# A hybrid decoder block on eight cores: the attention's projections, gates and masks placed between attention units instead of ahead of each head

### What does this kernel compute?

```python
h = rmsnorm(x, attn_norm_g[l])
proj = h @ w_in[l]
hq, hf, hi, hg, aq, ak, av, gl = jnp.split(proj, IN_SPLITS, axis=-1)
y_hg = hgrn2_mix(hq, hf, hi, hg, lb_all[l], hg_out_norm_g[l]) @ w_branch_hg[l]
qh = rmsnorm(aq.reshape(B, S, AT_HEADS, AT_DH), q_norm_g[l]).transpose(0, 2, 1, 3)
kh = rmsnorm(ak.reshape(B, S, AT_HEADS, AT_DH), k_norm_g[l]).transpose(0, 2, 1, 3)
att = moba_attention(qh, kh, vh, rel_bias_table)
...
# in moba_attention, for each query: the mean key of each block of 256 keys gates it
kmean = jnp.mean(kb.astype(f32), axis=3)
gate = jnp.einsum('bhqd,bhnd->bhqn', qc.astype(f32), kmean)
gate = jnp.where(jnp.arange(NB) < cur, gate, -jnp.inf)
_, sel = lax.top_k(gate, topk)          # the 3 past blocks that it attends to, beside its own
```

### What does the change do?

- A head's jobs are no longer a row. Each has a place between the units (`AFTER0` for head 0, `AFTER` for the others), counted from the head's first unit; places below 0 lie among the units of the head before. The list of units runs through all heads without a break.
- Gates, selection and masks are done slot by slot ("g" and "m" items) for the slots 2 to 7, with two mask tiles in turn; they and the sums of squares ("s") are now users of the ring.
- K and Q jobs write to bank 4 alone; the next one waits until VectorE has written the one before. The attention's output has one bank, 3, and its product is begun one unit later at a slot's start.
- K and Q are normalised 3 items after their job (1 before that for the sums); before it was 2.
- The table spreads all items, norm tiles too, by cost over all 64 steps.
- `PVLAG` is 4 and not 5, the mask buffer holds 4 chunks and not 6; the attention tile `att_tm`, `v_tm` and `rs_t` lose a buffer or share one; the six P tiles get space of their own.
- At the start the weights Wf and Wk are loaded ahead of the constants, and the x tiles 6 and 7 wait for Wk.

```diff
+SUMLAG = 1
+KNLAG = 3
 NSLOT = 20
-NORM_STEPS = 4
-PVLAG = 5
-NCHUNK = 6
+PVLAG = 4
+NCHUNK = 4
...
-    gm = rs3[0][:, 0:256].rearrange("p (i n) -> p i n", i=16)
-    top8 = rs3[1][:, 0:128].rearrange("p (i n) -> p i n", i=16)
-    m0 = ar.alloc([128, 16, 16], BF16)
-    kmf = ar.alloc([128, 16], F32)
+    gm = ar.alloc([128, 2, 16], F32)
+    top8 = ar.alloc([128, 2, 8], F32)
+    m0 = ar.alloc([128, 2, 16], BF16)
...
-    att_tm = ar.two([128, 2, 128], BF16)
+    att_tm = ar.alloc([128, 2, 128], BF16)
...
-    v_tm = ar.two([128, 4, 128], BF16)
+    v_tm = ar.alloc([128, 4, 128], BF16)
...
-    rs_t = ar.alloc([128, 256], F32)
+    rs_t = L1_t[:, 0:256]
...
+    AFTER = {("q", 2): -25, ("q", 0): -21, ("q", 1): -17, ("k", 0): -13, ("k", 1): -11, ("v", 0): -9, ("k", 2): -8,
+             ("v", 1): -6, ("k", 3): -4, ("g", 2): -4, ("m", 2): -2, ("v", 2): -2, ("g", 3): 0, ("m", 3): 2,
+             ("k", 4): 2, ("v", 3): 5, ("g", 4): 7, ("q", 3): 8, ("m", 4): 9, ("k", 5): 11, ("v", 4): 14,
+             ("g", 5): 16, ("m", 5): 18, ("k", 6): 22, ("v", 5): 25, ("g", 6): 27, ("k", 7): 29, ("m", 6): 29,
+             ("v", 6): 34, ("g", 7): 36, ("m", 7): 38, ("v", 7): 42}
...
+    for h_ in range(H):
+        for n_, ((kind, i_), p_) in enumerate((AFTER0 if h_ == 0 else AFTER).items()):
+            placed.append((72 * h_ + p_, n_, kind, h_, i_))
+    placed.sort()
+    ITEMS = [("n", 0, t_) for t_ in range(4 + LAG)]
...
+    for u_ in range(-20, NUNIT + PVLAG + 4):
+        if u_ >= 0:
+            ITEMS.append(("u", u_ // 72, u_))
+        for _, _, kind, h_, i_ in [e_ for e_ in placed if e_[0] == u_]:
+            while h_ == 0 and kind in "kqv" and tiles < (8 * i_ + 8 if kind == "q" else 4 * i_ + 4) + LAG:
+                ITEMS.append(("n", 0, tiles))
+                tiles += 1
+            ITEMS.append((kind, h_, i_))
...
+    PEND = [-1] * SUMLAG + IS_KQ
+    PEND2 = [-1] * KNLAG + IS_KQ
...
+        slots = 64 * NSLOT
+        total = sum(JOB_COST[i[0]] for i in ITEMS[done:]) + 64 * sum(H_COST)
...
+        us = [u - PVLAG - 1, u - PVLAG]
+        return [v for v in us if 0 <= v < NUNIT and (v == us[0]) == (v in STARTS)]
...
+                if k0 == "s":
+                    pe.wait_ge(S["kq_ln"], i0 + 1)
...
+                elif k0 == "g":
+                    pe.wait_ge(S["g_gm"], i0 + 1)
+                elif k0 == "m":
+                    pe.wait_ge(S["g_mT"], i0 + 1)
...
+        def k_job(h, i):
+            n = KQ_AT[("k", h, i)]
+            if n >= 1:
+                pe.wait_ge(S["kq_out"], n)
...
+                mm = pe.matmul(PS[4][:], Wk[:, kt, :], hT[:, kt, i * 512:(i + 1) * 512], start=(kt == 0), stop=(kt == 7))
...
+            bank = ring("s", n)
             pe.wait_ge(S["kq_sq"], n + 1)
-            if q < 2:
-                if h > 0:
-                    pe.wait_ge(S["a_tm"], 8 * h - 1 + q)
-            else:
-                pe.wait_ge(S["kq_ln"], n - 1)
-            pe.matmul(PS[3 + n % 2][:], ones_bf[:], sq3[n % 2], start=True, stop=True).then_inc(S["kq_ones"], 1)
-
-        def v_job(h, x):
-            G = JOBS[x][1]
-            bank = ring("v", 20 * h + x)
+            pe.matmul(PS[bank][:], ones_bf[:], sq3[n % 2], start=True, stop=True).then_inc(S["kq_ones"], 1)
...
+        def gate(h, s_):
+            bank = ring("g", 6 * h + s_ - 2)
+            pe.wait_ge(S["km"], 8 * h + s_ + 1)
+            pe.wait_ge(S["kq_out"], KQ_AT[("q", h, s_ // 2)] + 1)
...
+            if n == 0:
+                pe.wait_ge(S["kq_out"], max(KQ_AT[("k", h, s_)], KQ_AT[("q", h, s_ // 2)]) + 1)
...
-            O = PS[3 + s_ % 2]
-            if n == 0 and s_ >= 2:
-                pe.wait_ge(S["a_tm"], gs - 1)
-            if ui == 2:
-                pe.wait_ge(S["g_mT"], 2 * h + 1)
+            O = PS[3]
+            if n == 0:
+                pe.wait_ge(S["v_out"], gs + 1)
+                if gs >= 1:
+                    pe.wait_ge(S["a_tm"], gs)
...
-            dve.scalar_tensor_tensor(out=dst, in0=PS[RB[(kind, 20 * h + x)]][:], scalar=gcol, in1=rs3[n % 2],
+            dve.scalar_tensor_tensor(out=dst, in0=PS[4][:], scalar=gcol, in1=rs3[n % 2],
...
+                    evac(EVAC_AT[x])
+                if 0 <= x - 2 < NUNIT and (x - 2) % 72 in MASK_AT:
+                    mask_mul(x - 2)
...
     def pool_main(pool):
+        pool.dma_start(out=Wf, in_=w_cols(C_HF, 0)).then_inc(S["wf_in"], 16)
+        pool.dma_start(out=Wk, in_=w_cols(C_AK, 0)).then_inc(S["wk_in"], 16)
...
+        sp.wait_ge(S["wk_in"], 16)
+        for ti in range(6, 8):
+            x_tile(ti)
```

More of the change, by code:

```diff
@@ L189, in build_program @@
     mask_in = ar.alloc([128, NCHUNK, 2, 256], BF16)
[L190 to L196, removed]
+    mask_out = ar.two([128, 256], BF16)
+    sq3 = ar.two([128, 512], BF16)
+    rs3 = ar.two([128, 512], F32)
+    PT = [ar.alloc([128, 512], BF16) for _ in range(6)]
     w_off = ar.off
@@ L300, in build_program @@
     NSTEP = 64 + T_OH // NSLOT
[L302 to L318, removed]
-    def item_table():
[L322 to L331, removed]
+    def item_table():
+        table = []
+        done, spent = 4 + LAG, 0.0
+        slots = 64 * NSLOT
+        total = sum(JOB_COST[i[0]] for i in ITEMS[done:]) + 64 * sum(H_COST)
+        for x in range(NSLOT * NSTEP):
             spent += H_COST[x % NSLOT]
-            while done < len(ITEMS) and spent + 0.5 * JOB_COST[ITEMS[done][1]] <= total * (x + 1) / slots:
-                spent += JOB_COST[ITEMS[done][1]]
+            while done < len(ITEMS) and spent + 0.5 * JOB_COST[ITEMS[done][0]] <= total * (x + 1) / slots:
+                spent += JOB_COST[ITEMS[done][0]]
                 done += 1
@@ L362, in build_program @@
         elif kind == "u":
[L363 removed]
+            if x_ < NUNIT:
+                users.append(("u", x_))
             if x_ in TR_AT:
[L365 to L372 removed]
+                users.append(("tr", TR_AT[x_]))
+        elif kind == "v":
+            users.append(("v", 8 * h_ + x_))
+        elif kind in "gm":
+            users.append((kind, 6 * h_ + x_ - 2))
+        if pend >= 0:
+            users.append(("s", pend))
     RB = {u_: i_ % 3 for i_, u_ in enumerate(users)}
@@ L426, in norm_tr @@
             t.then_inc(S["n_tr"], 1)
[L428 to L443, removed]
+        def k_job(h, i):
+            n = KQ_AT[("k", h, i)]
+            if n >= 1:
+                pe.wait_ge(S["kq_out"], n)
+            if i == 0:
+                pe.wait_ge(S["wk_in"], 16 * (h + 1))
+            if h == 0:
+                pe.wait_ge(S["n_hT"], 4 * i + 4)
+            for kt in range(8):
+                mm = pe.matmul(PS[4][:], Wk[:, kt, :], hT[:, kt, i * 512:(i + 1) * 512], start=(kt == 0), stop=(kt == 7))
+            mm.then_inc(S["kq_mm"], 1)
@@ L444, in kq_job, with q_job @@
+        def q_job(h, i):
+            n = KQ_AT[("q", h, i)]
+            if n >= 1:
+                pe.wait_ge(S["kq_out"], n)
+            pe.wait_ge(S["wq_in"], 16 * (h + 1))
+            if h == 0:
+                pe.wait_ge(S["n_hT"], 8 * i + 8)
+            for kt in range(8):
+                mm = pe.matmul(ps2(4), Wq[:, kt, :], own512(kt, i), start=(kt == 0), stop=(kt == 7))
             mm.then_inc(S["kq_mm"], 1)
         def sums(n):
-            h, q = n // 12, n % 12
+            bank = ring("s", n)
@@ L459, in v_job @@
+        def v_job(h, G):
+            bank = ring("v", 8 * h + G)
             if G == 0:
                 pe.wait_ge(S["wv_in"], 16 * (h + 1))
+            if h == 0:
+                pe.wait_ge(S["n_hT"], 4 * G + 4)
             for i in range(4):
@@ L466, in v_job, with mask_tr, qk @@
             mm.then_inc(S["v_mm"], 1)
[L468 to L471, removed]
-            mm.then_inc(S["g_mm"], 1)
-        def masks(h, half):
-            bank = 4 if half == 0 else ring("mt", h)
-            pe.wait_ge(S["g_m0"], 2 * h + half + 1)
-            for i in range(8):
-                mm = pe.transpose(out=psb(bank)[0:16, i * 128:(i + 1) * 128], in_=m0[:, 8 * half + i, :],
+        def gate(h, s_):
+            bank = ring("g", 6 * h + s_ - 2)
+            pe.wait_ge(S["km"], 8 * h + s_ + 1)
+            pe.wait_ge(S["kq_out"], KQ_AT[("q", h, s_ // 2)] + 1)
+            for i in range(2):
+                mm = pe.matmul(PS[bank][:, i * 16:i * 16 + 2 * s_ + 2], QT[:, (2 * s_ + i) * 128:(2 * s_ + i + 1) * 128],
+                               kmT[:, 0:2 * s_ + 2], start=True, stop=True)
+            mm.then_inc(S["g_mm"], 1)
+        def mask_tr(h, s_):
+            bank = ring("m", 6 * h + s_ - 2)
+            pe.wait_ge(S["g_m0"], 6 * h + s_ - 1)
+            for i in range(2):
+                mm = pe.transpose(out=psb(bank)[0:2 * s_ + 2, i * 128:(i + 1) * 128], in_=m0[:, i, 0:2 * s_ + 2],
                                   identity=ident[:])
             mm.then_inc(S["g_mtr"], 1)
-        def qk(h, ui):
-            s_, n = UNITS[ui]
-            u = 72 * h + ui
+        def qk(h, u):
+            s_, n = UNITS[u % 72]
```

(92 more changed lines are left out.)

331 lines of the change are left out of this document (148 added, 183 removed), and 4 rows, old and new, of the table AFTER0.

### What did one profiled run look like?

How to read it: one execution, slowest core, us unless ns; L and a number is a source line. 1 busy time by engine, 2 the same in 40 slices (tenths; PEclk the granted TensorE clock), 3 DMA queues, 4 the chain that set the end, 5 groups by cost and what they waited for, 6 DMA issues and landing times.

```text
span 2056.4 us, 45324 instructions; the slowest of 8 cores (2036.8 to 2056.4 us)
## 1 busy us (share of the span) xinstructions
PE 1825.2 (89%) x15456; PEld 1157.6 (56%) x15456; DVE 1114.9 (54%) x2604; ACT 1022.7 (50%) x1996; POOL 465.5 (23%) x661
## 2 busy tenths in 40 slices
PE   2768888888888898888888888899999999999999
PEld 1446757757657667667667567444444444444444
DVE  2566767756767767768668578222236334444111
ACT  3776767766767767768668578211125111111000
POOL 3332312312212322322222223223331111110000
PEclk9889999999999999999999999899999999999999
DMA  9312403303403312323223123434449378430333
GB/s 205 114 62 50 70 2 59 61 1 59 60 1 65 55 15 64 43 28 65 28 35 67 19 39 71 71 35 41 42 99 271 38 90 98 42 39 4 103 113 102
DMA packets 199741, 129.66 MB, mean 63 GB/s; under 512 B 143872, under 2 KB 181856, under 8 KB 199520
## 3 DMA queue, kind: packets, MB, share of 16 engines
q0 software_dynamic: 143984, 42.48, 20.5%
q1 hardware_dynamic: 55536, 84.30, 14.4%
HBM read 152.19 MB, written 17.02 MB: 82 GB/s over the span
## 4 chain that ended last, share of the span: by engine, by line
PE 64%; DVE 10%; issue 10%; ACT 9%; DMA 5%; POOL 1%; DVEq 0%; ACTq 0%; SPq 0%; POOLq 0%
PE ps L1346 7%; PE ps L1351 7%; PE ps L1370 7%; PE ps L588 4%; PE ps L437 4%; PE ps L464 4%; PE ps L526 3%; PE ps L1169 3%; PE ps L1173 3%; PE ps L1182 3%; PE ps L1177 3%; PE ps L636 2%; PE ps L443 2%; ACT arena L712 2%; PE ps L492 2%
## 5 line engine op out<-in xcount | busy, mean ns | idle before, releaser
L712 ACT ACTIVATE arena<-ps 128x512 bf16<-128x512 f32 (+1 forms) x560 | 310.3, 594 | 95.9 <-PE ps L500 73.2
L526 PE MATMUL ps<-arena 128*128 128x129 bf16 x2240 | 220.8, 223 | 8.7 <-DVE arena L860 8.2
L860 DVE TENSOR_TENSOR arena<-arena 128x512 bf16<-128x512 bf16 x480 | 206.1, 453 | 28.5 <-ACT arena L712 20.9
L1048 POOL TENSOR_SCALAR arena<-arena 128x128 bf16<-128x128 f32 x256 | 112.5, 455 | 401.4 <-DVE arena L935 342.5
L492 PE MATMUL ps<-arena 128*128 128x256 bf16 x576 | 157.2, 273 | 39.4 <-ACT arena L712 18.0
L526 PEld LDWEIGHTS ps<-arena 128*128 128x128 bf16 x2240 | 168.3, 99 | 28.5 <-issue 13.6
L1380 ACT ACTIVATE arena<-ps 128x512 f32<-128x512 f32 x88 | 52.4, 597 | 248.9 <-PE ps L1346 248.9
L1346 PE MATMUL ps<-hT,arena 128*128 128x512 bf16 x704 | 168.0, 382 | 3.3 <-DVE ohgT L1391 3.3
L1351 PE MATMUL ps<-hT,arena 128*128 128x512 bf16 x704 | 167.5, 381 | 0.0
L588 PE MATMUL ps<-hT,arena 128*128 128x512 bf16 x512 | 150.5, 398 | 18.6 <-DMA arena<-w_in 17.7
L437 PE MATMUL ps<-hT,arena 128*128 128x512 bf16 x512 | 128.4, 396 | 24.3 <-ACT hT L698 14.3
(11 more groups left out here) (188 smaller groups left out, 3552.6 us busy)
## 6 DMA issues: line engine op xcount, KB each, us to landing
arena<-mask_d SPq DMA_DIRECT2D x240, 128.0 KB, 3.3
arena<-w_in POOLq DMA_DIRECT2D x72, 256.0 KB, 7.2
attT<-x_seq SPq DMA_DIRECT2D x16, 512.0 KB, 4.8
ohgT<-x_seq SPq DMA_DIRECT2D x16, 512.0 KB, 4.4
hT<-x_seq SPq DMA_DIRECT2D x16, 512.0 KB, 9.9
out<-hT SPq DMA_DIRECT2D x16, 512.0 KB, 8.6
hT<-out SPq DMA_DIRECT2D x32, 256.0 KB, 2.7
out<-hT SPq DMA_DIRECT2D x32, 256.0 KB, 2.0
```

The source lines that it names most:

```text
L526: mm = pe.matmul(O[:, qi * 130:qi * 130 + 129], P[:, c:c + 128], Vaug[:, 2 * n + r_, 0:129], start=(n == 0 and r_ == 0 and qi == 0), stop= ...
L712: act.activation(out=PT[u % 6][:, 0:w], in_=PS[RB[("u", u)]][:, 0:w], func=AF.Exp).then_inc(S["a_exp"], 1)
L860: dve.tensor_tensor(out=P, in0=P, in1=mask_in[:, c % NCHUNK, i % 2, :].unsqueeze(1).broadcast_to([128, 2, 256]), op=ALU.mult).then_inc(S[" ...
```

### What were the times without the change?

| before | us |
|---|---|
| time, median of 3 runs | 2054.62 (2049.41 to 2054.69) |
| the profiled execution, its time | 2057.92 |
| span of its slowest core (core 0) | 2056.4 |
| spans of the 8 cores | 2036.8 to 2056.4 |
| busy over the span: PE / DVE / ACT / POOL | 1825.2 (89%) / 1114.9 (54%) / 1022.7 (50%) / 465.5 (23%) |
| mean granted TensorE clock of core 0 | 0.973 |

### Did it help?

The edit cost 2.9% of the run time.

The changed kernel takes 2115.35 us (median of 4 runs) and the kernel before 2054.65 us: 60.7 us more, a ratio of 1.0293, 95% interval 1.0259 to 1.0327. One run of the changed kernel and some of later kernels, in which the cores of a die ran slower at a lower granted clock, are left out of the ratios but not of the medians; without that run the changed kernel's median is 2113.88 us.

The account below looks back on a forecast made before the run. The prediction took TensorE to bound the first stage: 2054.6 - 40 (start) - 30 (job rows) + 13 (output bank) + 10 to 20 (ring) is about 2010 us, and some 8 us from the clock gives 2002; range 1960 to 2040.

Parts of the forecast that it names:

- The premise: First stage: TensorE is the bound, busy 46.58 of 50 us where units run without jobs; only its idle time counts.
- The start: 40 us saved: First 200 us: loading Wf first and spreading norm tiles fills TensorE's waits for Wf, K's normalisation and a norm tile; 40 us.
- The 8 us that the clock was to give: Start: the granted clock's recovery may give some 8 us more, taking about 2010 us to 2002.
- The job rows: 30 us saved: Q jobs' 19.1 us wait for normalisation, with K, V and gate jobs waiting for the same line, hidden; 30 us saved.
- two or more units: Job rows: bank 4 and two or more units between jobs hide the normalisation chain; part of the 30 us.
- 13 us for the output bank: Attention output: each of 64 slots waits 0.2 us for the one bank's evacuation; 13 us added.
- 10 to 20 us for the ring: Ring banks: sums, gates and masks take some 200 from the scores, at 0.05 to 0.1 us each; 10 to 20 us added.
- The strongest way to the other side: Ring users released by late VectorE hold up scores 0.5 us each, 100 us in all; about 2085 us; chance of slower 0.11.

### Why was the prediction wrong?

The forecast was 2002 us and faster; the kernel takes 2115.35.

**The premise: TensorE is the bound, it is fullest where units run without jobs, so only its idle time at the start and in the job rows counts.** This step failed, first in what it read. The stretch of the kernel before in which TensorE is busy 46.58 of 50 us (250 to 300 us) is a head's row of jobs. The first three lines are of this stretch: six K jobs (L437), four V jobs (L464) and the scores of 6 units (L492). The last is a stretch of units without jobs (columns: TensorE, weight load, VectorE, ScalarE, GpSimd, granted clock, DMA share, GB/s):

```profile
L437 PE MATMUL ps<-hT,arena 128*128 128x512 bf16 x48 | 11.3, 379 | 0.0
L464 PE MATMUL ps<-arena,hT 128*128 128x128 bf16 x128 | 7.8, 219 | 0.0
L492 PE MATMUL ps<-arena 128*128 128x256 bf16 x6 | 1.8, 297 | 0.0
...
350.00:400.00 50.00, 43.33 (x521) 36.20 (x519) 42.16 (x113) 39.33 (x83) 17.34 (x22) 0.97 0.42 73
```

So TensorE was no fuller among units than in the row of jobs, and VectorE was nearly as busy as it (42.16 against 43.33 us); in the row of jobs VectorE had room (30.34 of 50 us).

The premise failed too in taking TensorE's waits as time to be won one by one. In the first stage TensorE, ScalarE and VectorE each follow one program order with both streams in it, and none is full: before, from the ninth recurrence group to the last, TensorE is busy 911 of 1039 us, VectorE 737 and ScalarE 727. What counts is which engine comes late to the next hand-over. When the product of a slot was begun one unit later, TensorE's 15.0 us of waiting for the one output bank fell to 0.7, other waits for VectorE grew by 14 us, and the time stayed at 2115.07 us. Over the whole of that part the change gave TensorE 24.7 us more idle time, and 14.4 us more busy time for as many matmuls, a term that the forecast put at nothing.

**The term that was missing: VectorE's work.** The forecast priced no operation of VectorE. Selecting slot by slot and scaling block means job by job raise the gate and mask operations from 192 to 360, and their time with the idle time ahead of them from 49.1 to 97.0 us. This is the main cause that was shown, and it is half of the loss: with these operations cut to one comparison a slot (the selection left out) and one reduction a K job, the changed kernel fell by 30.0 us to 2085.36, while the kernel before with its selection left out stayed at 2054.70 us. There the selection runs while TensorE has V jobs that wait for nothing of it; among units it stands ahead of masks, evacuations and the recurrence. The cut takes away 64.7 us of VectorE, more than the 47.9 us that were added, so it prices these operations where they now stand and not the added ones alone. Leaving out the scaling of the block means alone, one operation a K job, gave 15 to 17 us.

**The start: 40 us saved.** Nothing was saved; 15 of the 51.8 us that the first stage lost lie there. Wf's 17.7 us are gone, but TensorE now waits 11.5 us for another weight (Whq), and 37.0 us for norm tiles where it waited 31.3 for a norm tile and a ring bank. Up to 200 us it was busy 121.6 us before and 119.3 after. The forecast took waits for one weight and one tile as removable, where the DMA engines are 99% busy in the first 50 us in both kernels; ScalarE's waits for tiles of the input rose from 9.9 to 18.1 us (first 262 us), which fits that what is loaded later is waited for instead. The 8 us that the clock was to give did not come either: the granted clock was 0.92 over the first 247 us before and 0.87 over the first 262 us after. No run changed the start alone, so how its 15 us divide is open.

**The job rows: 30 us saved.** The waits for the normalised K and Q fell by less, from 45.6 us (Q jobs 19.1, K jobs 10.0, gates 7.8, output transposes 4.6, V jobs 4.1) to 25.8 (K 18.2, Q 7.6), and the sums of squares, which never waited before, wait 23.3 us. The step that failed is that "two or more units" hide the chain from a job to its normalised K or Q: an item was taken for longer than it is. TensorE's order of time in the changed kernel, two units and then a K job (L456) with its sum (L473):

```profile
603.43 0.27 PE L515 MATMUL ps<-arena 128*128 128x256 bf16 x1
603.53 0.27 PE L523 MATMUL ps<-arena 128*128 128x256 bf16 x1
603.64 0.39 PE L550 MATMUL ps<-arena 128*128 128x129 bf16 x4
603.88 0.27 PE L515 MATMUL ps<-arena 128*128 128x256 bf16 x1
...
607.72 1.89 PE L456 MATMUL ps<-hT,arena 128*128 128x512 bf16 x8
609.45 0.39 PE L627 MATMUL ps<-arena 128*128 128x128 bf16 x4
609.67 0.19 PE L493 MATMUL ps<-arena 128*128 128x6 bf16 x2
610.45 0.38 PE L473 MATMUL ps<-arena,ones_bf 128*128 128x512 bf16 x1 [0.58 <-ACT arena L738]
```

From one score matmul (L515) to the next unit's is 0.45 us, less than the 0.60 us of one square on ScalarE; between this K job and its sum stand only four matmuls of the recurrence and a gate (L493). Before, the next item was another job, which holds TensorE for 1.7 to 1.8 us. The whole chain (square 0.60, sum 0.38, logarithm 0.61 and exponential 0.63 on ScalarE, normalisation 0.75 on VectorE) is 3.0 us without any wait, by the times of its steps in this trace. But the lags could not simply be made longer: with the sums one item later the kernel took 2163.5 us, since VectorE then stood 85.5 us and not 30.0 for the chain; with sums and normalisation both later, 2129 us; with the sums at once, 2214.9 us.

**The new waits: 13 us for the output bank, 10 to 20 us for the ring.** The first size was right: the product waited 15.0 us for the evacuation. It set nothing, as said. The second was at its low end: scores waited 3.9 us for banks held by gates and masks (3.1 before), and gates 7.0 us for banks held by an exp. Against that, the scores' waits for banks held by output and V copies fell from 13.3 to 5.7 us.

**The strongest way to the other side**, that things released by VectorE hold up TensorE, with 2085 us, was the right direction, with too small a chance (0.11) and as a matter of PSUM banks only.

The Trainium skill, page "Perfetto Trace Analysis", section "Optimization Strategy", says that where the most contended engine changes between regimes, interleaving them may improve performance. Here rows of jobs and units alone were two regimes, but TensorE was the busiest engine in both (46.58 and 43.33 of 50 us in the stretches above), and this interleaving lost 2.9%, half of it to small operations that the rows of jobs had covered.

**What stays open.** The other 30.7 us, between the two kernels without these operations, belong to the start, places, lags, banks and single buffers together. That places alone are worth as much is shown: V jobs set right behind K and Q jobs, with nothing else changed, cost 53 us. How the 30.7 us divide was not settled. One rival shows in the traces and was not tested alone: ScalarE stands in its one order for each job among units. These are its waits for K jobs, whose result it squares, before and in the changed kernel (250 to 1290 us, core 0):

```profile
ACT arena L725 <- PE ps L437: 49.7, 35, 3.8
...
ACT arena L738 <- PE ps L456: 88.2, 50, 4.1
```

Its waits for K, Q and V jobs together are 147.0 us before and 197.5 after, and with the selection left out still 151.4 and 194.0: this difference stays when VectorE's operations go. The jobs were not put back into a row within the changed kernel, since K and Q jobs on one bank need others between them.

### What carries over to other kernels?

Before long jobs are spread among short units, look up by its lines what a busy stretch holds, and count what ran under the jobs for nothing: here the selection and the chain from square to normalisation were covered by jobs of 1.8 us and came into the open between units of 0.45 us. When in-order engines hand work to each other at 70 to 88% busy, take the wait that a change removes as worth nothing until the engine that releases it is shown to be earlier; price each operation that is cut into pieces on the engine that runs it. And when work is cut finer, keep the number of small dependent operations low: one of 172 ns for each of 64 jobs was some 16 us of 60.

### What did the runs show of the hardware?

A VectorE operation's time hardly falls with its size at the small end: 172 ns for 2 columns (the block means), 182 ns on average for 12 to 32 of the slots' masks (172 for 12, 192 for 32), 293 ns for 128. The Trainium skill, page "VectorE: DVE Perf Modes", section "The TRN2 errata", says that each instruction pays a fixed latency and that many small tiles pay it each; these rows agree.

A small operation that waits for the one just ahead of it on VectorE had idle time of 0.11 to 0.17 us ahead of it each time (L841 7.2 us in 64, L859 8.2 us in 48), against operations of 0.17 to 0.18 us: two thirds of the work's own time, or nearly all of it.

The granted clock at the start was not higher with the norm tiles spread: 0.92 on average over the first 247 us before, 0.87 over the first 262 us after, with TensorE busy 66% and 65% of the stretch.
